# Reordering the SyncE transfers of a chunked recurrent mixer stage

## The diff under test

SyncE's program in `prompt_mixers` is rearranged; nothing that the compute engines do is touched. The rows of tile t+1 are asked for at the end of body t-1 rather than in body t-1 near its start; the tile gated in body t is stored, and the next output gates are loaded, right after the gating rather than in the middle of the body after. The waits on `u` go; a wait on `bd` comes in. The third load of rows at the start of the stage moves into the first `advance`, and the two first loads of gates no longer wait for `u`.

```diff
@@ -1762,27 +1762,19 @@
-            def save(t):
-                sp.wait_ge(S("gated"), t + 1)
-                sp.dma_start(d["yT"][t], yt[t % 2][:]).then_inc(y_out[t % 2], 16)
-
             def advance(t):
                 u = t % 2
                 if t + 1 < TILES:
+                    sp.wait_ge(S("bd"), t * 2)
+                    load_rows(t + 1, 1 - u)
                     sp.wait_ge(S("round"), t * 2)
                     load_b(t + 1, 1 - u)
                     sp.wait_ge(S("mo"), t)
                     load_a(t + 1, 1 - u)
-                if t < TILES:
-                    sp.wait_ge(S("u"), t * U + 2)
-                if t + 2 < TILES:
-                    load_rows(t + 2, u)
-                if t >= 2:
-                    if t < TILES:
-                        sp.wait_ge(S("u"), t * U + 6)
-                    save(t - 2)
-                    if t < TILES:
-                        load_g(t, u)
+                sp.wait_ge(S("gated"), t)
+                sp.dma_start(d["yT"][t - 1], yt[1 - u][:]).then_inc(y_out[1 - u], 16)
+                if t + 1 < TILES:
+                    load_g(t + 1, 1 - u)
 
             load_rows(0, 0)
             load_b(0, 0)
@@ -1795,13 +1787,10 @@
             load_rows(1, 1)
             load_b(1, 1)
             load_a(1, 1)
-            sp.wait_ge(S("u"), 2)
-            load_rows(2, 0)
             load_g(0, 0)
             load_g(1, 1)
             for t in range(1, TILES + 1):
                 advance(t)
-            save(TILES - 1)
             sp.wait_ge(S("states"), 3)
```

## The program it belongs to

```python
def mixer(h, w_in, b_in, ..., w_out, st):
    z = (h @ w_in + b_in).astype(F32)
    mq, mk, mv, mo, mi, mf, gqkv, gg, gb, ga, hq, hf, hi, hg = split_cols(z)
    hm, C1, n1, m1 = mlstm_scan(heads(mq, M_HEADS), ...)
    ym = head_rmsnorm(hm, out_norm[:M_W]) * jax.nn.sigmoid(mo)
    ...
    hgd, Sg1 = gdn_scan(gq, gk, heads(gv, G_HEADS), beta, lg, Sg0.astype(F32))
    yg = head_rmsnorm(hgd, out_norm[M_W:M_W + G_W]) * jax.nn.silu(gg)
    ...
    hh, Sh1 = hgrn_scan(heads(hq, H_HEADS), heads(kk, H_HEADS), heads(hi, H_HEADS), heads(lf, H_HEADS), Sh0.astype(F32))
    yh = head_rmsnorm(hh, out_norm[M_W + G_W:]) * jax.nn.silu(hg)
    y = jnp.concatenate([ym, yg, yh], axis=-1).astype(h.dtype) @ w_out
    return y, (C1, n1, m1, Sg1, buf1, Sh1)

def trunk(x, c, states, params):
    ...
        h = rmsnorm(x, norm_pre_mix[l]) * (1 + sc1) + sh1
        y, st1 = mixer(h, ...)
        x = x + g1 * rmsnorm(y, norm_post_mix[l])
        h = rmsnorm(x, norm_pre_ffn[l]) * (1 + sc2) + sh2
        f = jnp.square(jax.nn.relu(h @ w_ff1[l])) @ w_ff2[l]
        x = x + g2 * rmsnorm(f, norm_post_ffn[l])
```

## Where the time went without the edit

| | us |
|---|---|
| time, median of 3 runs | 3849.66 (3846.03 to 3851.43) |
| the profiled execution's own time | 3846.03 |
| its span in the trace | 3844.2 |
| first to last SyncE transfer of `rb` in the prompt mixers | 985.7 to 1741.9 |
| first to last gating at L2320 | 1099.3 to 1913.1 |
| stretch 960 to 1930: PE, DVE, ACT, POOL busy | 698.90, 683.44, 307.42, 401.39 |
| stretch 960 to 1930: granted TensorE clock, DMA share | 0.83, 0.21 |

### Profiler output for the unedited kernel

One profiled execution on the slowest core, in us unless ns is written; L12 is line 12 of the kernel. 1 busy time (PEld: TensorE's weight loads), 2 busy tenths in 40 slices (PEclk: granted clock), 3 DMA queues, 4 the chain that ended last, 5 costly groups with the idle time before them and its releaser, 6 DMA issues. The chain is left out here.

```text
span 3844.2 us, 55397 instructions
## 1 busy us (share of the span) xinstructions
PE 3330.0 (87%) x22914; PEld 3032.1 (79%) x22914; DVE 1921.0 (50%) x2538; ACT 1354.3 (35%) x2084; POOL 432.9 (11%) x450
## 2 busy tenths in 40 slices
PE   4899999995477777777645988999999999999998
PEld 3899999994377677676644867999999999999987
DVE  6233323221487777778644763445454454454465
ACT  6243323220232333333202543333343343343354
POOL 0000000000354444435130000000000000000000
PEclk6999999997698888888867999999999999999999
DMA  5222223225222222212013657334334434444353
GB/s 184 60 55 62 63 68 91 84 68 202 94 72 73 70 66 83 73 54 71 31 48 132 221 181 260 132 127 181 140 115 173 148 132 176 147 152 156 133 196 115
DMA packets 233041, 450.52 MB, mean 117 GB/s; under 512 B 42028, under 2 KB 115938, under 8 KB 228674
## 3 DMA queue, kind: packets, MB, share of 16 engines
q1 hardware_dynamic: 230666, 428.34, 33.1%
q10 hardware_dynamic: 2128, 18.56, 1.2%
HBM read 363.38 MB, written 83.47 MB: 116 GB/s over the span
## 5 line engine op out<-in xcount | busy, mean ns | idle before, releaser
L2732 PE MATMUL ff_p<-ff_h_hi,ff_w_hi 128*128 128x384 f32 (+1 forms) x1536 | 502.4, 327 | 24.2 <-DMA ff_h_lo<-tmp_h 24.2
L2734 PE MATMUL ff_p<-ff_h_hi,ff_w_lo 128*128 128x384 f32 (+1 forms) x1536 | 502.6, 327 | 0.0
L2733 PE MATMUL ff_p<-ff_h_lo,ff_w_hi 128*128 128x384 f32 (+1 forms) x1536 | 501.7, 327 | 0.0
L412 PE MATMUL pin_pz<-hi,pin_whi 128*128 128x424 f32 (+1 forms) x1320 | 469.6, 356 | 14.2 <-ACT pin_whi L440 14.2
L413 PE MATMUL pin_pz<-lo,pin_whi 128*128 128x424 f32 (+1 forms) x1320 | 467.4, 354 | 0.0
L414 PE MATMUL pin_pz<-hi,pin_wlo 128*128 128x424 f32 (+1 forms) x1320 | 467.2, 354 | 0.0
L2751 PE MATMUL ff_p<-ff_w_lo,ff_f_hi 128*128 128x512 f32 (+1 forms) x1088 | 426.7, 392 | 0.0
L2752 PE MATMUL ff_p<-ff_w_hi,ff_f_lo 128*128 128x512 f32 (+1 forms) x1088 | 426.4, 392 | 0.0
L2750 PE MATMUL ff_p<-ff_w_hi,ff_f_hi 128*128 128x512 f32 (+1 forms) x1088 | 423.9, 390 | 0.0
L2835 DVE TENSOR_TENSOR ff_w_lo<-ff_w,ff_w_hi 128x1024 fp32r<-128x1024 f32 x192 | 235.2, 1225 | 345.1 <-ACT ff_w_hi L2783 345.1
L2783 ACT ACTIVATE ff_w_hi<-ff_w 128x1024 fp32r<-128x1024 f32 x192 | 203.6, 1061 | 388.6 <-PE ff_p L2752 384.2
(11 more groups left out here) (504 smaller groups left out, 5630.0 us busy)
## 6 DMA issues: line engine op xcount, KB each, us to landing
ff_w<-in_w_unit SPq DMA_DIRECT2D x192, 512.0 KB, 5.5
ff_w<-in_w_unit SPq DMA_DIRECT2D x48, 2048.0 KB, 8.1
tmp_z<-pin_z SPq DMA_DIRECT2D x32, 1024.0 KB, 5.2
mix_rb<-tmp_rows_p SPq DMA_DIRECT2D x16, 1152.0 KB, 5.7
pin_w<-in_w_in SPq DMA_DIRECT2D x33, 512.0 KB, 7.9
gat_wa<-in_w_ada ACTq DMA_DIRECT2D x8, 2048.0 KB, 22.2
mix_zb<-tmp_z SPq DMA_DIRECT2D x16, 640.0 KB, 5.0
tmp_h<-op_h_hi SPq DMA_DIRECT2D x17, 512.0 KB, 4.3
```

What stands on the lines that cost most here:

```text
L412: pe.matmul(pz[:, g, 0:n], whi[:, u, k], hi[:, k, at:at + n], start=(k == 0), stop=False)
L2732: pe.matmul(dst, w1_hi[:, u, k], hi, start=(k == 0), stop=False)
L2733: pe.matmul(dst, w1_hi[:, u, k], lo, start=False, stop=False)
L2734: mm = pe.matmul(dst, w1_lo[:, u, k], hi, start=False, stop=(k == KT - 1))
```

## On the chip

Slower: a run takes 0.74% more time than it did.

The changed kernel takes 3877.43 us (median of 12 runs, 3869.22 to 3901.2) against 3852.29 us for the kernel before beside it (12 runs, 3846.03 to 3860.22). The ratio is 1.0074, 95% interval 1.0054 to 1.0092: slower, by 28 us on the ratio. The two profiled executions lie further apart, 3883.73 against 3846.03 us, so differences between the two traces overstate the loss by some 10 us; their kind and place are what counts.

A forecast was written before the change was run, and what follows sets the result against it. The prompt mixers were taken as bound by a chain between TensorE and VectorE, with GpSimd beside it; 16 tiles times nothing gave 0 us, so 3850 us, unchanged, range 3838 to 3864 us.

The forecast's parts named there:

- No work is added or removed: Prompt mixers: the change issues the same loads and stores at other times, removing and adding no work.
- The rows still land in time: Rows asked for after the gating, read 27.8 us later; landing at worst 12.8 us plus about 1 us issuing, 14 spare.
- the sum is 0 us on the path that sets the end: Prompt mixers, all tiles: no data lands too late, so the change costs 16 tiles times nothing.
- The strongest way to a slower time: First product of a body, loop turn: transfers delay instruction fetch 3 us in six turns, lower clock after; about 3870 us.

## Looking back

### Why the prediction was wrong

The prediction was no change, 3850 us (3838 to 3864), with slower by over 0.2% at 0.22. It came out slower by 0.74% (1.0054 to 1.0092), 3877.43 us.

The main cause: the change issues the store, the output gates and the rows, 2176 KB, in one burst right behind the gating. Some 4 to 5 us after the gating a block of 16 KB of instructions has to be fetched through the same DMA engines. With the burst in front of it the block started 8.7 us after the gating instead of 5.1 (medians), and TensorE, in the short products of the scores (the products at the end of a body), ran out of instructions and stood still. Twelve stops of 0.7 to 3.1 us came up in the scores and at the first products of bodies that do not turn the loop, and each ended 1.3 to 1.5 us after the end of such a block. Its waits for issue rose from 0.2 to 17.5 us in the scores and from 43.0 to 49.9 us at the first product of a body. An idle memory-to-memory transfer of 1152 KB, added to the kernel before at that place and with its own transfers left as they were, cost 0.37%, and twice that transfer cost 1.5%; the whole burst issued later, behind the loads of `za`, cost nothing (0.9996), and so did the change with the rows alone put back where they were asked for before (0.9994).

Point by point:

- *No work is added or removed.* Right: 7846 products between the first and the last gating before and after, and the same loads and stores.
- *The rows still land in time, at worst 12.8 us after they are asked for, with 14 us to spare.* Right: they landed in 8.7 us (median; 9.0 at most; 5.7 before), and no engine waited for a transfer between the first and the last gating.
- *So the sum is 0 us on the path that sets the end.* This is the step that failed. The sum counted transfers only by who waits for their data. It had no term for the other user of the DMA engines, the instruction queue, although the page before showed one (195 packets, 3.19 MB) and the trace showed TensorE stopping for up to 4.5 us for nothing but its issue.
- *The strongest way to a slower time: the burst delays the fetch at the turn of the loop by 3 us, six times, with a lower clock behind it, 3870 us.* This named the right mechanism, a fetch held up by the burst, but put it at the wrong place, and the time near the measured one is in part luck. At the turns of the loop, five and not six, the wait did not grow: it was 4.0 to 4.7 us before and 2.7 to 3.5 us after the change. What is new are stops of 1.6 to 3.1 us in the scores of every second body, and stops of 0.7 to 2.9 us at the first product of the bodies that do not turn the loop. Its chance should have been the larger one, since the rows it stood on already showed TensorE standing still for its own issue, a few us behind the place where the burst was to go.

The Trainium skill, "Runtime: NRT & Kernel Launch", section "Instruction fetch mechanics", says that an engine's instruction memory is refilled in blocks of 16 KiB while it executes, that a taken branch to a page outside the window forces a fetch before execution goes on, and that the cost of crossing a block is mostly hidden. The trace agrees with the block (packets of 16,384 bytes), with the branch (4.0 to 4.7 us at each of the five turns of the loop before), and, for the scores of the kernel before, with the hidden rest (0.2 us of waits in all). It does not agree once the block is late: in the scores, where 80 products go by in 1.1 us, a late block cost up to 3.1 us after the change and up to 6.0 us with the idle transfer made twice.

The Trainium skill, "DMA: Bandwidth & Descriptors", section "Queues, rings and completion order", says that a DMA engine goes round its queues by turns, one packet at a time. If the turns came after every record of this trace, the block would have slipped in near the front of the burst. In the twelve bodies after the change whose block came late it started when 1.97 to 2.23 of the 2.23 MB had been taken up, so it waited for nearly all of it. With the idle transfer made twice it was 1.64 to 2.10 of 2.36 MB, so there it did overtake a part. Which records make up one packet of that rule, the traces don't show.

Where the time went, in the traces. From a gating to VectorE's product `lt` in the next body the 14 bodies take 192.4 us instead of 154.4, 38 us more: 24 us are the longer waits for issue at the two places named, and the rest goes with slower products around them (TensorE is busy 118.0 us there instead of 100.1, with the same products).

The granted clock fell from 0.86 to 0.79 between the first and the last gating, a mix of the two levels of 2.4 and 1.2 GHz. In the body gated at 1492.76 us before, TensorE had no stop and later 10.2 us at the lower level; after the change TensorE stops for 2.6 us in the same body (gated at 1512.67 us there) behind its scores, at the first product of the next one, and 20.4 us at the lower level follow right behind. The rows of the views by windows, before and after:

```profile
1516.80:1527.00 10.20, 7.01 (x37) 6.78 (x38) 6.71 (x10) 2.09 (x5) 1.74 (x2) 0.50 0.15 62
```

```profile
1524.00:1544.40 20.40, 20.40 (x118) 19.41 (x115) 15.19 (x18) 4.04 (x10) 13.27 (x6) 0.50 0.17 57
```

Not every piece at the lower level stands behind a stop of its own body. In the body gated at 1450.37 us after the change, the clock was at the lower level from 1452.3 to 1455.8 us, ahead of the stop at 1458.4 us; the group of 12 products that follows the gating took 2.34 us there instead of 1.58.

From `lt` to the next gating the bodies take 6.2 us less, 623.4 against 629.6. That gain is VectorE's: one small product on the mLSTM state is 4.11 us long when it starts inside GpSimd's big product `hk`, and 0.35 us when it starts ahead of it. Before and after, the line in total (busy us, mean ns):

```profile
L2269 DVE TENSOR_TENSOR mix_cm<-mix_cm,mix_dc 128x195 f32<-128x195 f32 x15 | 34.8, 2322 | 0.0
```

```profile
L2258 DVE TENSOR_TENSOR mix_cm<-mix_cm,mix_dc 128x195 f32<-128x195 f32 x15 | 16.0, 1066 | 0.0
```

Before, the product is held in seven of the 14 bodies, all without a stop, and from `lt` to the gating these take 45.7 to 47.1 us, the others 43.6 to 44.8. After the change it is held in two, one of them without a stop and one behind a stop of 1.2 us; in the others it comes ahead of GpSimd's, and 18.8 us of VectorE's time go away. The rows' transfer, which in the kernel before is issued at that same moment, has no part in it: with the rows alone moved behind the gating the instruction was still 4.11 us long whenever it started inside `hk`. So a part of the loss was given back. How large that part is was not tested apart.

Moving the rows alone, with the store and the gates left where they were, timed the same as before (0.9986 to 1.0018) although its trace has 10.0 us of waits in the scores. The waits at the first product of a body were 4.2 us shorter there, so 5.6 us are left, which that interval allows.

What stays open: it was not tried whether the stops go away with fewer instructions in the scores or without the loop. That the blocks that come late are TensorE's is read from its stops, in the scores of the loop's bodies always at the same place of the program, longer with every addition to the burst and ended 1.15 to 1.51 us after a block, and not from a label on the packets.

### What to carry to other kernels

Count the instruction fetch as a user of the DMA engines. A transfer that nobody waits for can still cost time when it is queued ahead of a stretch of many short instructions; look there for waits of TensorE for its own issue, and for packets of the instruction queue. Spread large loads over the body, or move them behind that stretch: here the same 2176 KB were free 12 to 20 us later, and 28 us dear behind the gating.

### What the runs showed of the hardware that was not expected

- The delay of an instruction block grows with the bytes ahead of it, and the price faster than the bytes: 1024 KB of store and gates cost nothing, 1152 KB of rows nothing that could be measured with an on-chip destination and 14 us from memory to memory (first block 1 us later), 2304 KB from memory to memory 58 us.
- A VectorE product of 128x195 took 0.35 us free and 4.11 us when it started within a GpSimd product of 4.27 us, to whose end it was held. The timeline after the change has both cases; here the long one:

```profile
1416.13 4.27 POOL L2147 TENSOR_TENSOR mix_hk<-mix_e,mix_zb 128x1792 f32<-128x1792 f32 x1
1416.51 4.11 DVE L2258 TENSOR_TENSOR mix_cm<-mix_cm,mix_dc 128x195 f32<-128x195 f32 x1
```

The Trainium skill, "SBUF — State Buffer", section "SBUF: two separate sides", says that VectorE and GpSimd share one pair of ports, which whichever starts first holds for its whole instruction, and that a VectorE instruction with two inputs in SBUF is held up by a GpSimd instruction that reads SBUF. All four inputs here lie in SBUF. The trace agrees: 1416.51 + 4.11 = 1420.62 us, and GpSimd's product ends at 1416.13 + 4.27 = 1420.40 us.
